# Router logits taken from the raw residual, with the norm's root and shift applied afterwards, in a two-layer trunk with a grouped mixture of experts

### What does this kernel compute?

```python
z = z + gt1 * merge_heads(o_na, o_mla, o_swa, w_out[l])
h = rms_norm(z, g_ffn[l]) * (1 + sc2) + sh2          # sc2, sh2: one pair for the prompt, one for the sample
z = z + gt2 * moe(h, w_router, b_router, w_gate[l], w_up[l], w_down[l])

def moe(...):
    scores = sigmoid(t @ w_router)                   # 384 tokens, 16 experts
    sel = scores + b_router                          # best group of 4 by the sum of its two best, then top 2 in it
    ...
    hg = einsum('nd,edf->nef', t, w_gate); hu = einsum('nd,edf->nef', t, w_up)
    a = silu(hg) * hu * gate[..., None]
    y = einsum('nef,efd->nd', a, w_down)
```

### Which lines change?

- The router's weights are multiplied beforehand by the gain `g_ffn * (1 + sc2)`, once for each of the two conditions (by GpSimd, into the 32 columns per tile that were half zeros), and the logits are taken from `zT`: tiles 0 to 6 ahead of the sum of squares, tile 7 behind it.
- The shift's share of the logits comes from a product of its own (`shiftw`); VectorE multiplies the logits by the root and adds it.
- ScalarE writes `hT = gain * zT` tile by tile within the output projection. The turned rows are scaled by the root in their copy out of PSUM. GpSimd then adds the shift to each row tile of 128 x 1024; the shift, spread over the partitions, comes through DRAM (`shscr`).
- `spread`, `normalise` and `modulate` of the second norm go.
- One-hots and slots come in parts of 1, 3, 4, 4 and 4 experts instead of four times 4.
- Conditioning chunks move: 6 and 7 of layer 1 to the end of its attention, others behind the router's rows.
- The lower half-splits of expert 0's gate weights come later on VectorE. In layer 0 the load that waits for the first gather is that of expert 1's up weights.

```diff
+PARTS_OF_SLOTS = ((0, 1), (1, 4), (4, 8), (8, 12), (12, 16))
...
+def ada_behind_step(i):
+
+    return {NS: ["A16"], NS + 1: ["A17", "B16"]}.get(i, [])
...
     if l:
-        return ["A16"], ["A17", "B16", "B17"], ["A110", "A111", "B110", "B111"], []
-    r = ada_jobs(ADA_ROUTE[0])
-    return r[0:1], r[1:3], r[3:5], r[5:]
+        return ["A110"], ["A111"], ["B110", "B111"], []
+    return ["A010"], ["A011"], ["B010", "B011"], ["A18", "A19", "B18", "B19"]
...
@@ TensorE
-                spread((l, "n2b"), roots_before(l, 1) + 1)
...
+                def raw_logits(ks):
+
+                    for k in ks:
+                        read_out(pe, (l, f"op{k}"))
+                        last = mm(logits[32 * (k % 4):32 * (k % 4) + 32, 0:T], wr32[:, k, :], zT[:, k, :], start=(k < 4), stop=(k >= 4),
+                                  skip_group_check=True)
+                    return last
+
+                raw_logits(range(KT - 1))
                 sums_of_added(l)
...
+                filled((l, "router"), raw_logits([KT - 1]))
+
+                pe.wait_ge(s_swr, 3 * (l + 1))
+                b = fill_begin((l, "shiftw"))
                 for k in range(KT):
...
+                    last = mm(b[:, 0:NT * NE], ones, swr[:, k, :], start=(k == 0), stop=(k == KT - 1))
+                filled((l, "shiftw"), last)
...
-                for j in route[2]:
+                for j in route[0] + route[1]:
                     ada(j)
...
+                for j in route[2]:
+                    ada(j)
@@ ScalarE
                     A_(sq_new[n % 2] if n else sq_sum, zT[:, n, :], ACT.Square).then_inc(s_sq, 1)
+                    if n == 0:
+                        act.wait_ge(s_gain, l + 1)
+                    for cond in range(2):
+                        ins = A_(hT[:, n, sel(cond)], zT[:, n, sel(cond)], ACT.Copy, scale=gain[:, 1, n, cond:cond + 1])
+                    ins.then_inc(s_zgain, 1)
...
+                def row_copies(t):
+
+                    copy((l, f"hr{t}0"), hrow[t][:, 0:512], 512, scale=ns[:, 1, t:t + 1])
+                    copy((l, f"hr{t}1"), hrow[t][:, 512:1024], 512, scale=ns[:, 1, t:t + 1])
+
+                def row_store(t):
+
+                    act.wait_ge(s_hrow, NT * l + t + 1)
+                    act.dma_start(hscr[t * P:(t + 1) * P, :], hrow[t]).then_inc(s_hscr, 16)
+
+                act.wait_ge(s_root, roots_before(l, 1) + 1)
+                row_copies(0)
+                act.wait_ge(s_logit, l + 1)
+                A_(rw[:, 0, :], rw[:, 0, :], ACT.Exp, scale=-1.0).then_inc(s_rexp, 1)
+                row_copies(1)
+                row_copies(2)
+                row_store(0)
+                for j in route[0]:
+                    ada_row(l, j)
                 first_expert_high(l, 1).then_inc(s_hi, 1)
...
+                row_store(1)
+                row_store(2)
+                for j in route[1] + route[2] + route[3]:
                     ada_row(l, j)
@@ VectorE
-                normalise((l, "n2b"), l, 1)
...
-                first_expert_low(0)
                 b = take(v, (l, "routerT"))
...
+                for t in range(NT):
+                    ins = stt(te(R[0])[:, t], te(R[0])[:, t], ns[:, 1, t:t + 1], b[:, t * NE:(t + 1) * NE], ALU.mult, ALU.add)
+                evac((l, "shiftw"), ins)
...
                     onehots(0)
                     slots(0)
+                    onehots(1)
+                    slots(1)
                     if p == 0:
-                        for j in route[2] if l else []:
+                        for j in route[2]:
                             ada(l, j)
...
+                    if p == 0:
+                        first_expert_low(0)
                     tokens_rest(0)
                     if p == 0:
                         first_expert_low(1).then_inc(s_lo, 1)
+                        onehots(NPS - 1)
                     rest(0, 1, 1)
@@ GpSimd
+                for cond in range(2):
+                    g.dma_start(shift_rows[cond].rearrange("p (k q) -> p k q", k=KT), shscr[l:l + 1, :, cond, :].to_broadcast([P, KT, P])).then_inc(s_shin, 16)
+                g.wait_ge(s_shin, 32 * (l + 1))
+                for t in range(NT):
+                    read_out(g, (l, f"hr{t}0"))
+                    read_out(g, (l, f"hr{t}1"))
+                    nc.gpsimd.tensor_tensor(hrow[t], hrow[t], shift_rows[1 if t == 0 else 0], ALU.add).then_inc(s_hrow, 1)
 
                 g.wait_ge(s_hscr, 16 * NT * (l + 1))
@@ SyncE
-                            if p == 0 and isinstance(i, int) and (e, kind) == (1, 2):
+                            if p == 0 and isinstance(i, int) and (e, kind) == (1, 2 if l else 1):
                                 sp.wait_ge(gathers(l, 0)[0][0], gathers(l, 0)[1][0] + 16)
```

More of the change, by code:

```diff
@@ L74, with part_of @@
 NB = 6
+PARTS_OF_SLOTS = ((0, 1), (1, 4), (4, 8), (8, 12), (12, 16))
+NPS = len(PARTS_OF_SLOTS)
+def part_of(e):
+    return [a <= e < b for a, b in PARTS_OF_SLOTS].index(True)
 CONST = {}
@@ L203, in job_order @@
                 n.append(f"T{i - LAG_T}")
-        n += [f"op{k}" for k in range(KT)]
+            n += ada_behind_step(i) if l else []
+        for k in range(KT):
+            n += [f"op{k}"] + (["B17"] if l and k == 0 else ["shift"] if k == 2 else [])
         r = route_steps(l)
-        n += r[0] + r[1] + ["n2b", "router", "hr00", "routerT"] + [f"hr{t}{h}" for t in range(NT) for h in range(2)][1:]
-        n += r[2] + ["rank"]
+        n += ["router", "shiftw", "routerT"] + [f"hr{t}{h}" for t in range(NT) for h in range(2)]
+        n += r[0] + r[1] + ["rank"] + r[2]
         order += [(l, j) for j in n] + [FROM_THIRD] + [(l, j) for j in r[3]]
@@ L490, in build @@
         s_wr = sem("s_wr")
+        s_gain = sem("s_gain")
+        s_zgain = sem("s_zgain")
+        s_swr = sem("s_swr")
+        s_shout = sem("s_shout")
+        s_shin = sem("s_shin")
+        s_logit = sem("s_logit")
+        s_hrow = sem("s_hrow")
         s_rexp = sem("s_rexp")
@@ L1149, in _ @@
                         values(i - LAG_PV)
+                    for j in ada_behind_step(i) if l else []:
+                        ada(j)
                 pe.wait_ge(s_o, 8 * (l + 1))
                 proj_out_plain(0)
+                if l:
+                    ada("B17")
                 for n in range(1, KT):
                     proj_out(n)
-                for j in route[0]:
-                    ada(j)
-                sums_of_added(l)
-                for j in route[1]:
-                    ada(j)
-                spread((l, "n2b"), roots_before(l, 1) + 1)
[L1162 to L1166, removed]
-                for k in range(KT):
[L1168 to L1172, removed]
+                    if n == 2:
+                        pe.wait_ge(s_mod, ADA_ALL.index((l, 7)) + 1)
+                        b = fill_begin((l, "shift"))
+                        filled((l, "shift"), turn_(b[0:2 * KT, 0:P], modT[:, l, 24:24 + KT, :].rearrange("p k c -> p (k c)"), ident))
+                pe.wait_ge(s_wr, 2 * (l + 1))
+                logits = fill_begin((l, "router"))
+                def raw_logits(ks):
[5 more added lines that the diff above has]
+                raw_logits(range(KT - 1))
+                sums_of_added(l)
+                filled((l, "router"), raw_logits([KT - 1]))
+                pe.wait_ge(s_swr, 3 * (l + 1))
+                b = fill_begin((l, "shiftw"))
+                for k in range(KT):
+                    last = mm(b[:, 0:NT * NE], ones, swr[:, k, :], start=(k == 0), stop=(k == KT - 1))
+                filled((l, "shiftw"), last)
                 read_out(pe, (l, "router"))
@@ L1177, in _ @@
                 filled((l, "routerT"), last)
-                for i in range(1, 2 * NT):
+                for i in range(2 * NT):
                     t, h = divmod(i, 2)
+                    pe.wait_ge(s_zgain, KT * l + 4 * h + 4)
                     turn4((l, f"hr{t}{h}"), lambda k: hT[:, 4 * h + k, t * P:(t + 1) * P])
-                for j in route[2]:
+                for j in route[0] + route[1]:
                     ada(j)
@@ L1231, in by_slot @@
                     def by_slot(q):
-                        pe.wait_ge(s_oneh, n * NG + q + 1)
-                        if q == NG - 1:
-                            pe.wait_ge(s_slot, n * NG + 1)
+                        pe.wait_ge(s_oneh, n * NPS + q + 1)
+                        if q == NPS - 1:
+                            pe.wait_ge(s_slot, n * NPS + 2)
+                        first, end = PARTS_OF_SLOTS[q]
                         for t in range(NT):
-                            for e in range(EPG):
-                                last = mm(bS[q][:, 4 * e:4 * e + 4], onehot[:, q, t, e, :], vals[:, t, q * EPG + e, 0:4],
-                                          start=(t == 0 and e == 0), stop=(t == NT - 1), skip_group_check=True)
+                            for e in range(first, end):
+                                last = mm(bS[q][:, 4 * (e - first):4 * (e - first) + 4], onehot[:, e // EPG, t, e % EPG, :],
```

(89 more changed lines are left out.)

44 lines of the change are left out of this document (24 added, 20 removed).

### Where does the old version spend its time?

How to read it: one execution, slowest core, us unless ns; L and a number is a source line. 1 busy time by engine, 2 the same in 40 slices (tenths; PEclk the granted TensorE clock), 3 DMA queues, 4 the chain that set the end, 5 groups by cost and what they waited for, 6 DMA issues and landing times.

```text
span 1128.5 us, 16008 instructions
## 1 busy us (share of the span) xinstructions
PE 1065.1 (94%) x5943; PEld 842.5 (75%) x5943; DVE 851.4 (75%) x1191; ACT 689.5 (61%) x867; POOL 156.2 (14%) x184
## 2 busy tenths in 40 slices
PE   5999998897999999999989999898899999999997
PEld 3798454693888888888868975577388888888876
DVE  5345656668899888888965547866889988988895
ACT  2323555544687777777724256754468777777763
POOL 0325200330011111111040011000111111111011
PEclk9999999998999999999999999999799999999997
DMA  9997888246999999999598462005599999999941
GB/s 349 347 343 221 321 299 282 87 141 269 369 356 372 369 378 365 379 380 382 225 367 258 149 215 101 1 1 192 212 385 361 382 373 379 380 376 365 364 186 57
DMA packets 82561, 319.87 MB, mean 283 GB/s; under 512 B 22465, under 2 KB 26927, under 8 KB 69693
## 3 DMA queue, kind: packets, MB, share of 16 engines
q1 hardware_dynamic: 67232, 285.58, 69.0%
q0 software_dynamic: 14160, 30.19, 7.8%
q10 hardware_dynamic: 1100, 3.23, 0.7%
HBM read 308.05 MB, written 30.57 MB: 300 GB/s over the span
## 4 chain that ended last, share of the span: by engine, by line
PE 81%; issue 7%; DVE 5%; ACT 2%; DMA 2%; SPq 1%; POOL 0%; DVEq 0%; ACTq 0%; POOLq 0%
PE bank L1220 16%; PE bank L1212 16%; PE bank L1213 16%; PE bank L1105 3%; PE bank L932 3%; PE bank L928 3%; PE bank L925 3%; PE bank L1271 2%; PE bank L1119 2%; PE bank L902 2%; PE bank L1137 2%; PE bank L997 2%; DMA ring<-in_w_in 2%; PE bank L1038 1%; PE bank L1301 1%
## 5 line engine op out<-in xcount | busy, mean ns | idle before, releaser
L1674 ACT ACTIVATE work_r<-ring 128x4096 fp32r<-128x4096 f32 x93 | 338.3, 3637 | 120.0 <-PE bank L1213 108.6
L2255 DVE TENSOR_TENSOR ring_r<-ring,work_r 128x4096 fp32r<-128x4096 f32 x92 | 404.2, 4417 | 5.6 <-ACT work_r L1674 5.6
L1212 PE MATMUL bank<-work_r 128*128 128x512 f32 x768 | 306.2, 399 | 4.1 <-issue 3.8
L1213 PE MATMUL bank<-work_r 128*128 128x512 f32 x768 | 301.1, 392 | 0.0
L1220 PE MATMUL bank<-ring_r,work_r 128*128 128x512 f32 x768 | 193.8, 394 | 0.0
L1212 PEld LDWEIGHTS bank<-work_r 128*128 128x128 f32 x768 | 145.3, 189 | 34.9 <-issue 4.6
L1220 PEld LDWEIGHTS bank<-ring_r,work_r 128*128 128x128 f32 x768 | 143.7, 188 | 32.3
L1213 PEld LDWEIGHTS bank<-work_r 128*128 128x128 f32 x768 | 145.0, 189 | 29.0
L2518 POOL DMA_INDIRECT work<-hscr,idx x32 | 38.9, 1215 | 360.5 <-PE bank L1271 248.5
L1530 ACT ACTIVATE work_r<-ring 128x512 fp32r<-128x512 f32 (+1 forms) x48 | 28.8, 603 | 71.5 <-PE bank L932 71.4
L1954 DVE TENSOR_TENSOR ring_r<-ring,work_r 128x512 fp32r<-128x512 f32 (+1 forms) x48 | 32.1, 677 | 50.7 <-ACT work_r L1530 50.7
(11 more groups left out here) (270 smaller groups left out, 1542.1 us busy)
## 6 DMA issues: line engine op xcount, KB each, us to landing
ring<-in_w_gate SPq DMA_DIRECT2D x32, 2048.0 KB, 10.7
ring<-in_w_up SPq DMA_DIRECT2D x32, 2048.0 KB, 11.2
ring<-in_w_down SPq DMA_DIRECT2D x32, 2048.0 KB, 10.7
ring<-in_w_ada SPq DMA_DIRECT2D x24, 2048.0 KB, 9.6
ring<-in_w_in SPq DMA_DIRECT2D x4, 2048.0 KB, 15.0
yscr<-hT POOLq DMA_DIRECT2D x2, 3072.0 KB, 12.8
ring<-yscr SPq DMA_DIRECT2D x6, 1024.0 KB, 7.2
ring<-in_w_out SPq DMA_DIRECT2D x4, 1280.0 KB, 6.3
```

Source lines behind the costliest of these rows:

```text
L1212: mm(b[:], x_hi[:, k, :], hi[:, k, half, :], start=(k == 0), stop=False)
L1213: last = mm(b[:], x_lo[:, k, :], hi[:, k, half, :], start=False, stop=False)
L1674: A_(w_hi[:, slot % 2, :], ring[slot][:], ACT.Copy).then_inc(s_hi, 1)
L2255: tt(ring_r[slot][:], ring[slot][:], w_hi[:, slot % 2, :].bitcast(F32), ALU.subtract).then_inc(s_lo, 1)
```

### What were the times without the change?

| what | value |
| --- | --- |
| time, median of 3 runs | 1129.28 us (1125.42 to 1129.49) |
| the profiled execution | 1130.51 us, span 1128.5 us |
| TensorE / VectorE / ScalarE / GpSimd busy | 94% / 75% / 61% / 14% of the span |
| TensorE in the chain of waits that ended last | 81% of the span |
| layer 0, 250.60 to 284.42 us: from the end of the output projection to expert 0's first product | 33.8 us |
| layer 1, 780.40 to 816.30 us: the same stretch | 35.9 us |
| one conditioning chunk on TensorE (L902), full clock / low clock | 1.92 / 3.64 us |
| TensorE's granted clock, 273.76 to 277.49 us | 0.50 |

### What did the forecast say?

A serial chain from root to gather was taken to bound the stretch before the experts, where TensorE lacks dense work. Gains of 13 us less 5 us given back make 8 us: 1121.5 us predicted, range 1113 to 1129.

### Did it help?

The edit hardly moved the run time (+0.34%).

The changed kernel takes 1131.68 us (median of 9 runs, 1129.9 to 1133.33) against 1129.28 us before. The ratio is 1.0034, with a 95% interval of 1.0024 to 1.0045: a third of a per cent slower. The profiled execution took 1131.33 us, its span is 1129.5 us.

What follows compares the result with a forecast made beforehand.

Steps and rivals of the forecast that it cites:

- slots of expert 0 would be ready some 9 us earlier: Layer 0's chain before the experts: with root spreading, normalise and modulate steps removed, expert 0's slots come some 9 us earlier.
- 3.5 us were forecast to be gained in layer 0 and 9.5 in layer 1: Expert 0's first product: 3.5 us of 8.5 gained in layer 0; near 807 instead of 816.30 in layer 1.
- strongest way to the other side: GpSimd's adds share memory with busy VectorE and take twice as long; stores and gather 7 us later, with dearer copies 1133 us.
- then a store of about 3 us: Before the gather: row stores follow GpSimd's three adds, about 3 us; the gather starts near 269 in layer 0.
- The exponential was put near 258.2 us: Layer 0's router: logits come from the raw residual during the root, so the exponential starts near 258.2 instead of 266.24.
- The costs given back: Moved conditioning chunks and ScalarE's scaled copies give back 5 us of the 13 gained.
- the two chunks behind layer 1's attention: Two conditioning chunks now behind layer 1's attention cost about 3 us net of idle time filled.
- ScalarE's scaled copies: Scaled copies between the splits of the output projection cost about 1 us per layer.
- The experts passed on what they got: The experts behind the first product are bound by TensorE and pass the gain on.
- the two chunks ran at a low clock as foreseen: Layer 0, between slots and tokens: two conditioning chunks with their turns stand on TensorE at a low clock.

### Why was the prediction wrong?

The forecast was 1121.5 us (1113 to 1129), faster; measured was 1131.68 us, slower than before by 0.34%, a band (within 0.5%) that had been given a chance of 0.28.

**Main cause.** The shift was moved to GpSimd, three adds of 128 x 1024 per layer at 2.4 us, and they ran while VectorE worked through its top-2 chain. While such an add runs, a VectorE operation with two inputs in SBUF does not get done until the add ends: three operations of 0.21, 0.36 and 0.36 us took 1.78, 2.45 and 2.38, which is 5.7 us per layer on the path to the first product of the experts. With the loads of the next expert's weights held back, so that the row stores land early with or without the adds, leaving the adds out took the time from 1132.84 to 1121.18 us, 11.7 us for two layers, and turned the change from slower (ratio to the kernel before 1.0046) to faster (0.994). From VectorE's first operation behind the exponential to expert 0's slots it is 14.6 us in each layer with the adds and 8.2 or 8.3 us without: the three held operations, and about 0.7 us more in TensorE's products between ranks and slots, which run at the low clock after TensorE has waited 6.8 us for this chain (four turns 1.09 us instead of 0.64).

The Trainium skill ("SBUF — State Buffer", "Who interferes with whom") states that a VectorE instruction with two SBUF inputs contends with a GpSimd instruction that reads SBUF, that the port pair which the two engines share is an exclusive lock, and that a VectorE instruction with at most one SBUF input, outside the modes that use two ports, does not contend with GpSimd. The traces here agree: the one-input operation and the reciprocal under the first add kept their 0.19 and 0.45 us, and of the two-input ones the first ends just behind the first add (261.28 us) and the third just behind the third (266.04 us).

**The step that failed:** "slots of expert 0 would be ready some 9 us earlier". They came 3.2 us earlier in layer 0 (273.29 against 276.44). The prediction costed the adds as a wait on the row stores only, with VectorE's chain left at its old durations. Without the adds the same slots came 10.0 us earlier than before, counted from the end of the output projection, so the rest of that step was sound. From the end of the output projection to the first product of the experts (the handover) 3.5 us were forecast to be gained in layer 0 and 9.5 in layer 1; measured were a loss of 2.7 and a gain of 3.6, together 0.9 us gained instead of 13, against costs of 4.2 us elsewhere. The prediction's strongest way to the other side had the contention upside down: it let the adds take twice as long, whereas they kept their 2.4 us and VectorE waited. That its 1133 us lies near the measured time is luck.

**A term that was mis-sized:** "then a store of about 3 us". In the kernel before, the six row stores landed in 2.6 to 3.3 us, but brought forward they fall among the loads of weights: in the changed kernel they took 7.1 to 9.3 us. With the adds left out the last 512 KB store took 9.71 us in layer 1, behind 2 MB weight loads issued some 12 us before it, and this put a second bound just behind the first: the gather of layer 1 started 23.2 us behind the end of the output projection, as late as with the adds (23.3), and the kernel only came level with the one before (ratio 1.0001). With the next expert's weight loads held back as well until the gather, the last store landed in 4.2 us, the start fell to 17.0 us, and the ratio from 1.0001 to 0.994. The Trainium skill's page "DMA: Bandwidth & Descriptors" ("Queues, rings and completion order") says that each DMA engine takes turns between the queues that have work for it, packet by packet. By that a store shares with the loads for as long as their backlog lasts, and the landings here agree (9.71 us with the loads ahead, 4.2 without).

**What held.** The exponential was put near 258.2 us in layer 0 and started at 258.58. The costs given back were put at 5 us and measured 4.2 in the stages, though split otherwise: the two chunks behind layer 1's attention were put at 3 us and cost 3.5 (2.16 us in the end of the attention, 1.37 where the last of their turns stands in the output projection), ScalarE's scaled copies were put at 1 us per layer and cost 0.6 us in layer 0's output projection and under 0.1 in layer 1's. The experts passed on what they got: 270.94 us against 270.92 in layer 1. In layer 0 the two chunks ran at a low clock as foreseen (5.71 us, granted clock 0.63 on average), behind an idle time of 6.8 us in which TensorE waited for VectorE's chain. The kernel without the adds and with the weights held back took 1121.18 us, near the forecast, and its handovers were 1.9 and 9.8 us shorter than before, where 3.5 and 9.5 had been forecast. But it leaves out the shift in the rows and holds back weights, so it does not save the forecast; it shows that the held VectorE operations and the late stores make up what was missing.

**What stays open.** The handovers of single traces vary by 1 to 2 us, and most of this is TensorE's clock: where the granted clock was 0.65 to 0.67 instead of 1.00 on the way to the exponential, the exponential came 0.9 to 1.2 us later. With the conditioning chunk of layer 0 moved this happened in layer 1 (handover 33.97 instead of 32.31 us), with the adds left out and the weights held back in layer 0. Why the clock falls there in some executions and not in others no run shows. The 1.0 us gained between the first product of layer 0 and the end of layer 1's attention is not explained. No complete kernel with both bounds taken away was run, for example with the adds on VectorE and the weights held back.

### What carries over to other kernels?

Before work goes to an idle GpSimd, look at what VectorE does in the same microseconds: if that is a chain of short operations with two SBUF inputs, each may wait for a whole GpSimd instruction, as here, and it can be cheaper to let VectorE do the work itself (3.7 us there against 5.7 us of holds here; the chain got 2.5 to 2.8 us shorter). When a path through DRAM (store, then gather) is shortened at its computed end, check also what its store shares the DMA queues with, since 512 KB stores issued behind megabytes of prefetched weights landed in 9 to 11 us instead of 3. And where two waits end at nearly the same time, removing one alone shows little: here leaving out the adds alone gave 4 us, holding back the weights alone nothing, both together 10.5 us.

### What was not expected of the hardware?

- Three VectorE operations of 0.21, 0.36 and 0.36 us took 1.78, 2.45 and 2.38 us under GpSimd adds of 2.41 us, while operations with one input ran through at 0.19 and 0.45 us.
- A row store of 512 KB took between 2.7 and 10.6 us to land in the same trace: 2.7 us when issued 1.8 us ahead of a 2 MB weight load, 9.8 and 10.6 us when issued just behind it.
- Half the conditioning work moved away from TensorE's block before the tokens gave back only 2.1 of 5.7 us, because the rest then ran wholly at the low clock (3.64 us for one chunk), and so did the tokens' turns behind it (1.91 against 1.05 us).
